# Gathering an expert's tokens with the picks as the stationary operand, and one block only where an item has one

### What does this kernel compute?

```python
def _moe(h, w_router, b_router, w1, b1, w2, b2):      # h: (256, 1024)
    logits = (h @ w_router + b_router).astype(jnp.float32)
    top_val, top_idx = lax.top_k(logits, 4)           # 4 of 32 experts
    probs = jax.nn.softmax(top_val, axis=-1)
    ...
    def body(acc, blk):                               # rows of one expert
        hid = h_pad[rows] @ w1[e] + b1[e]             # w1[e]: (1024, 2048)
        y = _clamped_swiglu(hid) @ w2[e] + b2[e]      # w2[e]: (1024, 1024)
        return acc.at[rows].add(y * wts[:, None].astype(y.dtype)), None
```

### What does the change do?

The gather is turned round: pick is now the stationary operand (64 slots wide) and h2 the moving one (512 columns), so that a block takes four matmuls and comes out as rows of tokens, the two halves of the channels on the two halves of the partitions of one bank. ScalarE copies the bank to x_rows, TensorE turns it with four transposes into the same bank, and ScalarE copies that into xs, whose layout is by block now. All engines concerned also read whether the next item is wide, and branch on it within the item: a narrow next item has only block A gathered. The weights of the slots are transposed, copied and compared for the blocks of the item alone. In a narrow item the scatter of the item before now comes ahead of the gather; in a wide one TensorE waits for the copy of the last xs before it goes on to the weigh transposes and the second product.

```diff
     unit = [at(f"unit{n}", 8 * n if n < 6 else 100 + 8 * (n - 6), [P, UK, UN]) for n in range(UPI)]
     hid = at("hid", 164, [P, 2, PAIRS, NF])
-    xs = at("xs", 172, [P, KT, SLOTS])
+    xs = at("xs", 172, [P, 2, KT // 2, 2, HALF_P])
+    x_rows = at("x_rows", 92, [P, 2, NF])
     hs = at("hs", 176, [P, 2, 2 * JH, HALF_P])
...
         unit_used, items_done = sem("unit_used"), sem("items_done")
         hid_out, ht_full, ht_out, y_out = both("hid_out"), both("hidT_full"), both("hidT_out"), both("y_out")
         glu_ok, sig_ok, hs_ok = both("glu_ok"), both("sig_ok"), both("hs_ok")
-        xs_full, xs_out = sem("xs_full"), sem("xs_out")
+        rows_full, rows_out, xs_full, xs_out = both("x_rows_full"), both("x_rows_out"), both("xs_full"), both("xs_out")
         sc_full, sc_out = sem("scatter_full"), sem("scatter_out")
...
             pe.matmul(b[:, 2 * E:3 * E], ones[:, :], sel[:, 0, :], start=True, stop=False)
             pe.matmul(b[:, 2 * E:3 * E], ones[:, :], sel[:, 1, :], start=False, stop=True).then_inc(d_full, 1)
-            def gather(halves=(0, 1), banks=(bank[7], bank[6])):
-                for half in halves:
-                    for kk in range(KT // 2):
-                        k = half * (KT // 2) + kk
-                        for t in range(LAT_TT):
-                            ins = pe.matmul(banks[half][:, kk * SLOTS:(kk + 1) * SLOTS], h2[:, t, k * P:(k + 1) * P], pick[:, t, :],
-                                            start=(t == 0), stop=(t == LAT_TT - 1))
-                    ins.then_inc(xs_full, 1)
+            X_BANKS = {A: bank[6], B: bank[7]}
+            def gather(blk, banks=X_BANKS):
+                for t in range(LAT_TT):
+                    for half in range(2):
+                        ins = pe.matmul(banks[blk][half * HALF_P:(half + 1) * HALF_P, :], pick[:, t, blk * HALF_P:(blk + 1) * HALF_P],
+                                        h2[:, t, half * NF:(half + 1) * NF], start=(t == 0), stop=(t == LAT_TT - 1), skip_group_check=True)
+                ins.then_inc(rows_full[blk], 1)
+            def turn(i, blk, banks=X_BANKS):
+                pe.wait_ge(rows_out[blk], i + 1)
+                for j in range(KT // 2):
+                    ins = pe.transpose(banks[blk][:, j * P:(j + 1) * P], x_rows[:, blk, j * P:(j + 1) * P], ident[:, :])
+                ins.then_inc(xs_full[blk], 1)
+            def xs_of(blk, k):
+                return xs[:, blk, k % (KT // 2), k // (KT // 2), :]
             pe.wait_ge(rank_ok, 1)
             b = d_open()
-            xs0_banks = (D_BANKS[(nd[0] - 2) % 4], b)
+            xs0_banks = {A: D_BANKS[(nd[0] - 2) % 4], B: b}
             mark["xs0_banks"] = xs0_banks
...
             pe.transpose(b[0:E, P:2 * P], ends[:, 1, :], ident[:, :])
             pe.transpose(b[0:E, 2 * P:3 * P], ends[:, 2, :], ident[:, :]).then_inc(d_full, 1)
             pe.wait_ge(pick_ok, 1)
-            gather((0,), xs0_banks)
+            gather(A, xs0_banks)
             pe.wait_ge(one_item_ok, 1)
...
             ins.then_inc(d_full, 1)
-            gather((1,), xs0_banks)
+            gather(B, xs0_banks)
+            turn(0, A, xs0_banks)
+            turn(0, B, xs0_banks)
+            pe.wait_ge(xs_out[B], 1)
             pe.wait_ge(d_empty, nd[0])
...
                         ins = pe.transpose(dst[part][:, g * P:(g + 1) * P], cols, ident[:, :])
                     ins.then_inc(ht_full[blk], 1)
-            def transpose_weigh(i, dst):
+            def transpose_weigh(i, blocks, dst):
                 pe.wait_ge(weigh_ok, i + 1)
-                for blk in range(2):
+                for blk in blocks:
                     for t in range(LAT_TT):
                         ins = pe.transpose(dst[:, (2 * blk + t) * P:(2 * blk + t + 1) * P], weigh[:, t, blk, :], ident[:, :])
                 ins.then_inc(sc_full, 1)
-            def item_pe(i, blocks):
+            def next_rows(i, blocks):
+                for blk in blocks:
+                    gather(blk)
+                for blk in blocks:
+                    turn(i + 1, blk)
+                if B in blocks:
+                    pe.wait_ge(xs_out[B], i + 2)
+                else:
+                    pe.sem_inc(rows_full[B], 1)
+                    pe.sem_inc(xs_full[B], 1)
+            def item_pe(i, blocks, next_wide):
                 wide = B in blocks
-                pe.wait_ge(xs_out, i * 2 + 2)
+                for blk in blocks:
+                    pe.wait_ge(xs_out[blk], i + 1)
                 if wide:
...
                     product(i, n, blocks, {A: bank[4 + n], B: bank[6 + n]},
-                            lambda blk, k: xs[:, k, blk * HALF_P:(blk + 1) * HALF_P])
+                            xs_of)
                 if wide:
...
                     pe.wait_ge(ht_out[B], i * 2 + 2)
-                    pe.wait_ge(pick_ok, i + 2)
-                    gather()
-                    pe.wait_ge(ht_out[A], i * 2 + 2)
-                    transpose_weigh(i, bank[4])
                 else:
                     pe.sem_inc(ht_full[B], 2)
                     pe.sem_inc(yb_full, 1)
-                    transpose_weigh(i, bank[6])
+                    transpose_weigh(i, blocks, bank[6])
                     transpose_hid(i, A)
                     pe.wait_ge(y_out[A], i + 1)
-                    pe.wait_ge(pick_ok, i + 2)
-                    gather((0,))
-                    pe.wait_ge(weighT_ok, i + 1)
-                    gather((1,))
                     pe.wait_ge(sc_out, i + 1)
                     scatter_block(A)
+                    pe.wait_ge(weighT_ok, i + 1)
+                pe.wait_ge(pick_ok, i + 2)
+                with pe.If(next_wide == 0):
+                    next_rows(i, [A])
+                with pe.Else():
+                    next_rows(i, [A, B])
+                if wide:
+                    pe.wait_ge(ht_out[A], i * 2 + 2)
+                    transpose_weigh(i, blocks, bank[4])
                 place = {hid_tile(slot): slot for slot in range(FF // P)}
...
                     product(i, PAIRS, [B], {B: bank[5]}, hs_of, uses=False).then_inc(yb_full, 1)
-                pe.wait_ge(xs_out, i * 2 + 3)
                 pe.wait_ge(hs_ok[A], i + 1)
...
             pe.wait_ge(b2_in, 16)
             items_pe = item_count(pe)
             with pe.Fori(0, items_pe) as i:
-                wide = item_of(pe, i)
+                wide, next_wide = item_of(pe, i), item_of(pe, i + 1)
                 with pe.If(wide == 0):
-                    item_pe(i, [A])
+                    item_pe(i, [A], next_wide)
                 with pe.Else():
-                    item_pe(i, [B, A])
+                    item_pe(i, [B, A], next_wide)
                 with pe.If(i == ITEMS_MIN - 1):
...
-            def take_xs(i, banks=(bank[7], bank[6])):
-                for half in range(2):
-                    act.wait_ge(xs_full, i * 2 + (half + 1))
-                    act.activation(xs[:, half * (KT // 2):(half + 1) * (KT // 2), :],
-                                   banks[half][:, :].rearrange("p (k c) -> p k c", c=SLOTS), ACT.Copy).then_inc(xs_out, 1)
-            def take_weights(i, src):
+            def take_rows(i, blk, banks={A: bank[6], B: bank[7]}):
+                act.wait_ge(rows_full[blk], i + 1)
+                act.activation(x_rows[:, blk, :], banks[blk][:, :], ACT.Copy).then_inc(rows_out[blk], 1)
+            def take_xs(i, blk, banks={A: bank[6], B: bank[7]}):
+                act.wait_ge(xs_full[blk], i + 1)
+                act.activation(xs[:, blk, :, :, :], banks[blk][:, :].rearrange("p (j h c) -> p j h c", h=2, c=HALF_P),
+                               ACT.Copy).then_inc(xs_out[blk], 1)
+            def take_next(i, blocks):
+                for blk in blocks:
+                    take_rows(i + 1, blk)
+                for blk in blocks:
+                    take_xs(i + 1, blk)
+                if B not in blocks:
+                    act.sem_inc(rows_out[B], 1)
+                    act.sem_inc(xs_out[B], 1)
+            def take_weights(i, blocks, src):
                 act.wait_ge(sc_full, i + 1)
-                for blk in range(2):
+                for blk in blocks:
                     ins = act.activation(weighT[:, blk, :, :], src[:, blk * SEQ:(blk + 1) * SEQ].rearrange("p (t c) -> p t c", c=P),
                                          ACT.Copy, accum_out=slot_prob[:, blk:blk + 1])
                 ins.then_inc(weighT_ok, 1)
-            def item_act(i, blocks):
+            def item_act(i, blocks, next_wide):
                 wide = B in blocks
...
                     for blk in blocks:
                         act.activation(hid[:, blk, n, :], bank[(6 if blk == B else 4) + n][:, :], ACT.Copy).then_inc(hid_out[blk], 1)
                 if not wide:
-                    take_weights(i, bank[6])
+                    take_weights(i, blocks, bank[6])
                 for blk in blocks:
                     act.wait_ge(glu_ok[blk], i + 1)
```

(30 more changed lines are left out.)

### What does the profiler show before the change?

One profiled execution on the slowest core, in us unless ns is written; L12 is line 12 of the kernel. 1 busy time (PEld: TensorE's weight loads), 2 busy tenths in 40 slices (PEclk: granted clock), 3 DMA queues, 4 the chain that ended last, 5 costly groups with the idle time before them and its releaser, 6 DMA issues.

```text
span 1461.1 us, 18794 instructions
## 1 busy us (share of the span) xinstructions
PE 1389.4 (95%) x6614; PEld 664.9 (46%) x6615; DVE 445.0 (30%) x929; ACT 349.9 (24%) x614; POOL 26.5 (2%) x72
## 2 busy tenths in 40 slices
PE   5999999999999989999999999999999999999995
PEld 2377544475444534434444543443334444445432
DVE  1126799973115212202221211121212112112113
ACT  3136501013012212212222322222213212223222
POOL 3000000001000000000000000000000000000001
PEclk9999999999999799999999999999999999999998
DMA  8433214340977799796999999999999998999994
GB/s 309 176 124 119 104 58 173 125 163 1 345 303 284 271 407 336 288 383 252 421 421 421 421 420 421 421 421 421 421 421 421 421 421 343 421 421 421 421 421 195
DMA packets 138777, 465.93 MB, mean 319 GB/s; under 512 B 8977, under 2 KB 9217, under 8 KB 138592
## 3 DMA queue, kind: packets, MB, share of 16 engines
q1 hardware_dynamic: 138752, 465.60, 80.0%
HBM read 464.52 MB, written 1.05 MB: 319 GB/s over the span
## 4 chain that ended last, share of the span: by engine, by line
PE 64%; SPq 17%; DMA 9%; ACT 3%; DVE 3%; issue 2%; POOL 0%; POOLq 0%; DVEq 0%; ACTq 0%
PE bank L720 30%; PE bank L369 20%; SPq L858 15%; DMA unit<-in_w_exp_in 9%; PE bank L675 5%; PE bank L586 2%; PE bank L736 1%; PE bank L397 1%; PE bank L455 1%; ACT hid L1177 1%; PE bank L530 1%; SPq L840 1%; PE bank L553 1%; PE bank L574 1%; PE bank L522 0%
## 5 line engine op out<-in xcount | busy, mean ns | idle before, releaser
L720 PE MATMUL bank<-unit,xs 128*64 128x512 f32 x2176 | 484.0, 597 | 22.9 <-DMA unit<-in_w_exp_in 18.3
L720 PEld LDWEIGHTS bank<-unit,xs 128*64 128x64 f32 x2176 | 152.4, 137 | 347.9 <-issue 288.1
L720 PE MATMUL bank<-unit,hs 128*64 128x512 f32 x1088 | 240.3, 595 | 0.0
L1577 DVE TENSOR_TENSOR swi<-bank,b1T 128x512 f32<-128x512 f32 x68 | 46.7, 686 | 430.7 <-PE bank L736 430.7
L720 PEld LDWEIGHTS bank<-unit,hs 128*64 128x64 f32 x1088 | 75.4, 137 | 148.3 <-issue 138.1
L1177 ACT ACTIVATE hid<-bank 128x512 f32<-128x512 f32 x68 | 40.0, 597 | 415.3 <-PE bank L720 415.3
L369 PE MATMUL bank<-weights,hT 128*128 128x512 f32 x320 | 137.7, 593 | 0.0
L675 PE MATMUL bank<-pick,h 128*128 128x128 f32 x1024 | 123.5, 280 | 1.8 <-DVE swi L1577 1.8
L675 PEld LDWEIGHTS bank<-pick,h 128*128 128x128 f32 x1024 | 120.5, 197 | 2.5 <-issue 2.3
L1320 DVE SCALAR_TENSOR_TENSOR yT<-u,wdwT,yT 128x256 f32<-128x256 f32 x240 | 116.4, 485 | 8.6
L1606 DVE SCALAR_TENSOR_TENSOR y_lo<-bank,slot_prob,y_hi 128x512 fp32r<-128x512 f32 x34 | 25.5, 751 | 242.4 <-ACT y_hi L1206 223.3
(11 more groups left out here) (271 smaller groups left out, 886.2 us busy)
## 6 DMA issues: line engine op xcount, KB each, us to landing
unit<-in_w_exp_in SPq DMA_DIRECT2D x248, 1024.0 KB, 17.3
unit<-in_w_exp_out SPq DMA_DIRECT2D x124, 1024.0 KB, 16.9
weights<-in_w_in SPq DMA_DIRECT2D x14, 2048.0 KB, 7.4
weights<-in_w_ada SPq DMA_DIRECT2D x12, 2048.0 KB, 9.5
weights<-in_w_gla_out SPq DMA_DIRECT2D x2, 2048.0 KB, 7.6
weights<-in_w_conv_out SPq DMA_DIRECT2D x2, 2048.0 KB, 13.8
weights<-in_w_out SPq DMA_DIRECT2D x2, 2048.0 KB, 11.5
b_ada_b<-in_b_ada SPq DMA_DIRECT2D x1, 2048.0 KB, 12.2
```

The source lines that it names most:

```text
L720: ins = pe.matmul(dst[blk][half * HALF_P:(half + 1) * HALF_P, :], tokens_of(blk, k), w[:, kk, half * NF:(half + 1) * NF], start=(k == 0), ...
L1577: dve.tensor_tensor(dst, banks[part][:, :].rearrange("p (j c) -> p j c", c=HALF_P), b1, ALU.add).then_inc(ht_out[blk], 1)
```

### How fast was the old version?

| | us |
|---|---|
| time, median of 3 runs | 1454.89 (1453.13 to 1455.53) |
| profiled execution, span | 1461.1 |
| TensorE busy | 1389.4 (95%) |
| VectorE busy | 445.0 (30%) |
| ScalarE busy | 349.9 (24%) |
| expert products (L720), xs and hs | 484.0 and 240.3 |
| gather matmuls (L675), x1024 | 123.5 |
| idle of TensorE put down to weights landing (L720) | 18.3 |
| longest idle of TensorE in the loop, put down to issue | 3.6 |
| transfers over the span | 465.93 MB, 319 GB/s |

### What happened to the run time?

Slower: a run takes 1.1% more time than it did.

The change makes the kernel slower: 1473.74 us (median of 4 runs, 1469.46 to 1476.49) against 1455.21 us (4 runs, 1453.13 to 1459.34) for the kernel before. The ratio is 1.0114, with a 95% interval of 1.0089 to 1.0139, so the change costs between 13.0 and 20.2 us, 16.6 by the ratio itself. A ratio is not the quotient of the two medians, which here is 1.0127.

What follows compares the result with a forecast made beforehand. Weight transfers at 421 GB/s pace most narrow items; TensorE sets the restart in wide ones. Start -1.0, first item -1.1, two narrow items +0.8, three wide +3.3, last -1.1, branch +0.8: +1.7, 1456.6 us, range 1452.0 to 1461.0.

Steps and rivals of the forecast that it cites:

- no change: Whole kernel: the forecast 1456.6 us counted as the same by the bound; chance 0.55, against faster 0.12 and slower 0.33.
- The price of a gather matmul: Gather in every item: 0.22 us per matmul of 512 columns, so four matmuls for a block take 0.9 us.
- Where the path goes: Expert loop: through wide-item stretches where transfers run dry, narrow items from loop start to second wide one, and last item.
- Narrow items: Narrow items: about 1.1 us saved; about 0.4 us later where the next is wide, +0.8 for two such items.
- Wide items: Three wide items: row copy waits for ScalarE's second sigmoid, second product starts 1.1 us later each, +3.3 us in all.
- The loop's start: Start of the expert loop: 1.0 us earlier than in the kernel before.
- Branch: New branch in the middle of an item, where TensorE has no queued work: perhaps +0.8 us in all.
- First and last item: First and last items of the expert loop: 1.1 us shorter each.
- The strongest way to slower: Branch and longer program cost over half a microsecond per path item, wide-item waits grow to 2.5 us: 1461 us; slower 0.33.

Runs made afterwards that it cites:

- five later ones: Profiles of the old gather restored, two waits removed, gather doubled, branch added to the kernel before, and the kernel before again: 490.6 to 491.2 us for that stretch.
- second profile of the kernel before: The kernel before, unchanged, profiled once more after the other follow-up runs; one time measured, 1451.86 us.
- the branch alone: Kernel before plus only a mid-item branch on whether the next item is wide, same old gather either side: 1460.65 us against 1458.87, ratio 1.0018.
- the first three experiments: Changed kernel with old gather restored (1459.62 us), with its two new waits removed (1468.44 us), and with gathers doubled ahead of wide items (1482.95 us).

### Why was the prediction wrong?

The change was forecast to cost 1.7 us (1456.6 us, range 1452.0 to 1461.0); it took 1473.74 us and costs 13.0 to 20.2 us. That is 1.1%, within the bound of 2% for "no change", but well clear of the noise and of the range.

**The main cause.** The turned gather, with its two ScalarE copies and its transposes, makes TensorE later at the few places where TensorE, and not the weight stream, sets the time: the narrow item ahead of each of the three wide items (+2.4 us each) and the wide items themselves (+1.1 us each), 10.5 us in all. Ahead of a wide item the 2.4 us are 1.42 us of transposes and 1.01 us of waiting for the last copy of xs; the gather of both blocks takes 3.65 us against 3.74, so it gives nothing back. With the old gather put back alone, and branch, one-block weights and scatter order as changed, the kernel took 1459.62 us against 1457.11 us for the kernel before beside it, ratio 1.0023 (0.9996 to 1.005); the changed kernel's ratio was 1.0114 (0.0091 more). With only the two new waits of those six places removed it took 1468.44 us, ratio 1.0068 (1.0043 to 1.0094). With the gather doubled only ahead of the wide items (3.42 us more in each) it took 1482.95 us, ratio 1.0154 (1.0102 to 1.0207), and the first two wide items started 3.3 and 3.4 us later each.

**The price of a gather matmul: the step that failed first.** A block's gather was priced at 0.9 us, four matmuls at 0.22 us. The 0.22 is what dividing a group's time by its count gives (484.0 us over 2176), but the profile has two rows for each of these float32 matmuls: the first product has 32 matmuls in the code for one block of a narrow item and x64 in the profile. So has the old gather: it is 16 matmuls in the code and x32 in the profile, and the 32 gather matmuls that the forecast and the account of the kernel before speak of are rows. A block's gather takes 1.94 us (x8), both blocks 3.65 us (x16), against 3.74 us for the old form: turning the operands saves nothing where both blocks are gathered. The Trainium skill says it in another way ("FP8 and Floating Point Precision", TensorE Precision Notes): a true float32 product is four passes through the array. By that and the 2.4 GHz that the granted clock of 1.00 means, 512 columns take an estimated 0.85 us; the trace has 13.95 us for 32 matmuls, 0.44 each, which would agree if the two column halves of a bank ran side by side, and no run isolates that.

**Where the path goes: right but for one item.** The forecast said that the weights, at 421 GB/s, pace most narrow items, and that the transfers run dry in wide items and are restarted by TensorE. From the second product of wide item 2 to the last w1 unit's first matmul ahead of wide item 3 it took 493.3 us before and 494.0 with the change in the first pair of profiles, and 490.6 to 491.2 us in the five later ones, whatever the gather. Narrow items that TensorE could do in 27.07 us there gained nothing; TensorE waited more for weights (23.2 us instead of 18.3). But the forecast counted two narrow items ahead of wide ones and gave no term to the third, which it left to the weights. From the first matmul on that item's last w1 unit to its second product it took 10.94 us with the change and 8.49 before: once the last w1 unit has landed, TensorE sets the time there too, +2.4 us.

**Narrow items.** Forecast: 1.1 us shorter, with the next item wide 0.4 us longer. Measured: 0.3 us shorter (27.07 against 27.39) and 2.4 us longer (22.97 against 20.52 us from first to second product). The order of events was as forecast; two blocks in 3.65 us instead of 1.8 put the whole chain behind them about 2 us later, which is the difference between 0.4 and 2.4. The three such items were to cost 0.8 us and cost 7.3, more than half of what the forecast missed.

**Wide items: right.** Forecast +1.1 us, because the copy of the rows must follow the second sigmoid. Measured 36.74 to 36.76 us to the second product against 35.66 to 35.68, and 35.56 once the copy was moved between the sigmoids. The wrong price did no harm here: even at 1.94 us the gather of the third wide item ended at 1217.71 us, and the second sigmoid, which the copy had to follow, at 1219.14.

**The loop's start: wrong side.** Forecast 1.0 us earlier, without a reason. From the first gather matmul to the first product it is 9.84 us with the change, with the gather at full clock, and 7.54 us in the second profile of the kernel before, which had part of it at half clock: 2.3 us later. (In the first profile of the kernel before the clock was half throughout, and it took 10.31 us.) TensorE now waits for the last copy of xs ahead of entering the loop, and its product follows that copy by 2.81 us, where it followed by 0.78 us before, when that wait stood inside. With the old gather and its wait put back and the rest of the change kept it took 8.28 us, so some 1.6 of the 2.3 us go with the turned gather and the place of its wait. These are single profiles, and no run changed the wait alone.

**Branch: near. First and last item: too much.** Forecast +0.8 us for the branch, and -1.1 us for each of the two items. The stop ahead of the second item grew by 0.6 us (3.61 to 4.20), and the branch alone gave a ratio of 1.0018 (0.9999 to 1.0038). The first item gained 0.2 us and the last 0.3, as one block's gather takes 1.94 us and not 0.9.

**The sum with measured terms:** start +2.3, first item -0.2 (without its first product, which the clock changes), stop +0.6, three narrow items ahead of wide ones +7.3, three wide items +3.2, last item -0.3: +12.9 us, just under the low end of the interval. Of the rest some may be clock: the first products of items 1 and 2 together took 32.8 to 33.8 us in the three profiles with the turned gather and 29.6 to 31.8 us in the four with the old one, about 2.5 us more on average. With three profiles against four that is a hint and not shown; it would bring the sum to 15.4, near the 16.6 us of the ratio. What makes up the rest stays open.

The strongest way to slower had been seen with 1461 us, in waits of 2.5 us in each wide item and in a branch of over half a microsecond per item. Neither came: the wide items lost 1.1 us each, and the branch alone left narrow items at 27.39 us. The narrow items ahead of the wide ones cost over twice as much as the wide ones.

### What carries over to other kernels?

Price a matmul from rows of the same type and shape by the matmuls of the code, not by the count of the profile, and check the count against the loop first. Where a stream of weights paces most of a kernel, list the few items in which the stream runs dry and cost the change there alone: here a change that lightened the common item (27.07 instead of 27.39 us) and added a copy and a wait to the rare one lost, even as TensorE's busy time fell by 28.7 us. When a matmul becomes matmul, copy, transpose and copy, look at what the copying engine must do first in its order, and into which bank the next product will go.

### What was not expected of the hardware?

The old gather took 3.74 to 3.84 us for 128 moving columns and 3.78 us for 64: halving the picks saves nothing in that form. Its weight loads take 3.66 us in a row in the kernel before (16 of 128 columns, 32 rows of the profile), nearly the whole of the gather, so it is they that seem to pace it. The Trainium skill has the load time going by the columns of the stationary operand ("TensorE: Matmul & The Clock Gate", LDWEIGHTS), and the rows agree in direction: a load row of the old gather has a mean of 197 ns for 128 columns, one of the first product 137 ns for 64.

Ahead of the loop's second item, and of no later one, TensorE stops for 3.6 to 4.5 us, put down to issue, in all seven profiles. The Trainium skill says that a taken branch out of the fetched window waits for a fetch of instructions ("Runtime: NRT & Kernel Launch", Instruction fetch mechanics); that fits a first jump back, but no run isolates it.

The granted clock fell to the lower level (0.50, 1.2 GHz) after that stop in six of the seven profiles, and during the first item's product in six; the kernel before had it once in the first product alone and once after the stop alone. Its time goes with the clock: of its 19 runs beside the first three experiments (1450.84 to 1463.52 us), the six with a mean granted clock of 0.985 to 0.987 took 1450.84 to 1451.91 us and the eight with 0.975 to 0.978 took 1459.02 to 1463.52. So one profile of each kernel could not price the clock.
